# A new order of calls on three engines, from the memory projection to y, in a hybrid decoder layer on eight cores

### What is the reference?

```
xn = rms_norm(x, norm_mix);  mem_n = rms_norm(mem, norm_mem)
proj = xn @ w_in                  # q_a k_a v_a | c_h c_b c_c | q_m
attn = sliding-window attention (8 query heads, 2 kv heads, window 128, ALiBi, sinks)
conv = c_b * (causal width-3 convolution of c_c * c_h)
mem  = cross-attention of 4 heads into 256 memory tokens
y   = x + concat(rms_norm(attn), rms_norm(conv), rms_norm(mem)) @ w_out
out = y + (silu(yn @ w_gate) * (yn @ w_up)) @ w_down       # yn = rms_norm(y, norm_ffn)
```

### Which lines change?

The change removes no instruction and adds none. It reorders calls in the four lists, from the memory projection to y; the FFN's loop is untouched. Piece by piece:

- TensorE: `turn_q(1)` goes behind the first half of the memory projection's second piece; each later `scores` pair stands between the two `turn_probs` ahead of it, and `scores(8, 9)` directly behind b1, ahead of `turn_probs(4)`; `scores(10, 11)` comes ahead of `out_conv(0, 0)`; the transposes of probabilities are spread among the w_out parts; `out_attn(1, 1)` and `turn_y(0, 1)` stand earlier.
- VectorE: `maxima` come in runs with the remainders `low(7)` to `low(10)` behind them; `conv_output` follows `convolve` at once; `low(9)` and `low(10)` stand behind `maxima(9)`.
- ScalarE: the same chains in matching order; the square sums of the memory's first tile and `high(6)` earlier; `square_y` between the halves of `high_y`.
- GpSimd: `fold("attn1")` one place earlier, ahead of `refine("attn0")`.

The core of the diff, TensorE's and VectorE's lists (ScalarE's follows the same pattern):

```diff
                 conv_channels("c0", 6, 1, conv_toks)
                 turn_probs(0)
+                scores(4, 5)
                 turn_probs(1)
-                scores(4, 5)
...
                 conv_channels("b1", B_PIECE, 1, own_toks)
+                scores(8, 9)
+                window_values(0)
+                mean_squares("conv", (4,), MEAN_C, range(T))
                 turn_probs(4)
                 turn_probs(5)
-                scores(8, 9)
-                window_values(0)
+                scores(10, 11)
                 out_conv(0, 0)
-                mean_squares("conv", (4,), MEAN_C, range(T))
+                turn_probs(6)
                 out_conv(1, 0)
-                turn_probs(6)
+                out_conv(0, 1)
                 turn_probs(7)
-                scores(10, 11)
+                turn_probs(8)
+                out_conv(1, 1)
+                window_values(1)
                 mean_squares("attn0", (0,), MEAN_A, (0,))
-                out_conv(0, 1)
-                turn_probs(8)
                 turn_probs(9)
-                window_values(1)
-                out_conv(1, 1)
...
                 maxima(1)
-                low(7)
+                maxima(2)
                 invert(0)
                 invert(1)
-                maxima(2)
                 maxima(3)
+                invert(2)
+                low(7)
...
                 maxima(7)
-                low(10)
+                convolve()
+                conv_output()
+                maxima(8)
+                low_conv()
+                invert(5)
                 invert(6)
-                invert(7)
-                conv_output()
-                low_conv()
-                maxima(8)
                 maxima(9)
                 group_means("conv")
+                low(9)
+                invert(7)
                 invert(8)
+                low(10)
                 invert(9)
...
                 low_mix("pv0", range(0, 4), 0, "attn0")
                 group_means("attn0")
+                maxima(10)
+                low_mix("pv1", range(0, 4), 1, "attn1")
+                maxima(11)
                 low(11)
```

More of the change, by code:

```diff
@@ L714, in _ @@
                 turn_probs(2)
+                scores(6, 7)
                 turn_probs(3)
-                scores(6, 7)
                 turn_km()
@@ L742, in _ @@
                 mean_squares("mem0", (6, 7), MEAN_C, (0,))
-                out_attn(0, 1)
+                out_attn(1, 1)
                 memory_values(1)
                 out_mem(0, 0)
+                mean_squares("mem1", (6, 7), MEAN_C, (1,))
                 out_mem(0, 1)
-                mean_squares("mem1", (6, 7), MEAN_C, (1,))
                 out_mem(1, 0)
-                out_attn(1, 1)
                 turn_y(0, 0)
                 turn_y(1, 0)
+                turn_y(0, 1)
                 out_mem(1, 1)
-                turn_y(0, 1)
                 gate_up(0, 0, "G", 0)
@@ L1009, in _ @@
                 take_kv(1)
+                exps(2)
+                scale_probs(0)
                 square_km()
-                scale_probs(0)
                 scale_probs(1)
                 high(8)
-                exps(2)
+                roots("km")
                 exps(3)
                 scale_probs(2)
-                scale_probs(3)
                 take_pT(0)
                 take_pT(1)
-                roots("km")
-                high(9)
                 exps(4)
                 exps(5)
+                scale_probs(3)
+                high(9)
                 take_pT(2)
@@ L1032, in _ @@
                 split_conv()
+                exps(8)
+                scale_probs(5)
+                exps(9)
+                take_pT(4)
+                roots("conv")
                 scale_probs(6)
                 scale_probs(7)
-                take_pT(4)
+                scale_probs(8)
                 take_pT(5)
-                exps(8)
-                exps(9)
-                roots("conv")
+                take_pT(6)
                 split_mix("pv0", range(0, 4), 0)
-                scale_probs(8)
+                take_pT(7)
+                take_pT(8)
                 scale_probs(9)
                 high(11)
-                take_pT(6)
-                take_pT(7)
-                take_pT(8)
+                split_mix("pv1", range(0, 4), 1)
                 take_pT(9)
@@ L1049, in _ @@
                 exps(10)
-                split_mix("pv1", range(0, 4), 1)
                 exps(11)
+                split_mix("mpv0", range(6, 8), 0)
+                scale_probs(10)
                 high(12)
-                scale_probs(10)
                 scale_probs(11)
-                split_mix("mpv0", range(6, 8), 0)
-                roots("attn1")
+                high(13)
                 take_pT(10)
                 take_pT(11)
+                roots("attn1")
                 roots("mem0")
-                high(13)
                 split_mix("mpv1", range(6, 8), 1)
@@ L1380, in _ @@
                 add("conv", 1, 0, None)
+                add("conv", 0, 1, None)
                 low_mix("pv0", range(0, 4), 0, "attn0")
                 group_means("attn0")
+                maxima(10)
+                low_mix("pv1", range(0, 4), 1, "attn1")
+                maxima(11)
                 low(11)
-                maxima(10)
-                maxima(11)
-                add("conv", 0, 1, None)
+                invert(10)
                 add("conv", 1, 1, None)
-                low_mix("pv1", range(0, 4), 1, "attn1")
-                invert(10)
-                invert(11)
-                low(12)
                 add("attn", 0, 0, "conv")
@@ L1394, in _ @@
                 group_means("attn1")
+                invert(11)
+                low(12)
+                low(13)
+                group_means("mem0")
                 add("attn", 1, 0, "conv")
-                group_means("mem0")
                 add("attn", 0, 1, "conv")
+                add("mem", 0, 0, "attn")
+                group_means("mem1")
                 low_mix("mpv1", range(6, 8), 1, "mem1")
-                add("mem", 0, 0, "attn")
                 add("mem", 0, 1, "attn")
-                low(13)
-                group_means("mem1")
                 add("mem", 1, 0, "attn")
@@ L1409, in _ @@
                 low_y("y0b")
-                low_y("y1b")
                 dve.wait_ge(s.squared, SQUARES.index("y") + 1)
                 mean("y", D)
+                low_y("y1b")
                 low(15)
+                low(16)
                 y_diagonals()
-                low(16)
                 scale_gate(0)
@@ L1494, in _ @@
                 fold("attn0", 0, 4, own(0))
+                fold("attn1", 0, 4, own(1))
                 refine("attn0")
-                fold("attn1", 0, 4, own(1))
                 refine("attn1")
```

34 lines of the change are left out of this document (15 added, 19 removed).

### Where does the old version spend its time?

How to read it: one execution, slowest core, us unless ns; L and a number is a source line. 1 busy time by engine, 2 the same in 40 slices (tenths; PEclk the granted TensorE clock), 3 DMA queues, 4 the chain that set the end, 5 groups by cost and what they waited for, 6 DMA issues and landing times.

```text
span 322.6 us, 4880 instructions; the slowest of 8 cores (318.7 to 322.6 us)
## 1 busy us (share of the span) xinstructions
PE 305.3 (95%) x1993; PEld 271.0 (84%) x1993; DVE 193.8 (60%) x248; ACT 169.6 (53%) x260; POOL 18.2 (6%) x67
## 2 busy tenths in 40 slices
PE   5699999999768999899999999999999999999996
PEld 5488888899545787899898999999999989898984
DVE  1385794895956746856928273655656454546443
ACT  3276787899479962668343443525243343534310
POOL 1001131003012210000000000000000000000000
PEclk9999999999979999999999999999999999999999
DMA  6999994451330332127774544554646473740003
GB/s 133 283 303 344 326 299 149 147 193 53 130 132 2 130 132 96 48 119 262 253 249 150 199 183 166 188 187 157 227 136 256 133 260 130 221 171 2 0 2 130
DMA packets 8950, 53.89 MB, mean 167 GB/s; under 512 B 1120, under 2 KB 1248, under 8 KB 3040
## 3 DMA queue, kind: packets, MB, share of 16 engines
q1 hardware_dynamic: 8928, 53.58, 48.9%
HBM read 52.52 MB, written 1.05 MB: 166 GB/s over the span
## 4 chain that ended last, share of the span: by engine, by line
PE 80%; DVE 8%; ACT 4%; DMA 3%; issue 1%; SPq 1%; POOL 1%; DVEq 0%; ACTq 0%
PE bank L154 25%; PE bank L155 25%; PE bank L156 25%; DMA x_then_y<-in_x 3%; DVE weights_low L1099 2%; PE bank L387 2%; DVE probs L1189 2%; DVE row_max L1194 1%; ACT weights_high L784 1%; ACT probs L908 1%; PE bank L571 1%; PE bank L544 1%; PE bank L558 1%; ACT probs L897 1%; DVE conv_sum L1232 1%
## 5 line engine op out<-in xcount | busy, mean ns | idle before, releaser
L1099 DVE TENSOR_TENSOR weights_low<-weights_raw,weights_high 128x2048 fp32r<-128x2048 f32 x44 | 100.8, 2291 | 45.2 <-ACT weights_high L784 45.2
L784 ACT ACTIVATE weights_high<-weights_raw 128x2048 fp32r<-128x2048 f32 x44 | 83.9, 1914 | 77.2 <-PE bank L156 77.2
L154 PE MATMUL bank<-y_high,weights_high 128*128 128x256 f32 x352 | 99.2, 282 | 0.9 <-DVE y_low L1277 0.9
L156 PE MATMUL bank<-y_high,weights_low 128*128 128x256 f32 x352 | 98.9, 281 | 0.0
L155 PE MATMUL bank<-y_low,weights_high 128*128 128x256 f32 x352 | 98.9, 281 | 0.0
L154 PEld LDWEIGHTS bank<-y_high,weights_high 128*128 128x128 f32 x352 | 66.3, 188 | 1.5 <-issue 1.1
L155 PEld LDWEIGHTS bank<-y_low,weights_high 128*128 128x128 f32 x352 | 66.3, 188 | 0.4
L156 PEld LDWEIGHTS bank<-y_high,weights_low 128*128 128x128 f32 x352 | 66.3, 188 | 0.0
L155 PE MATMUL bank<-weights_low,hid_high 128*128 128x512 f32 x88 | 34.8, 395 | 0.0
L156 PE MATMUL bank<-weights_high,hid_low 128*128 128x512 f32 x88 | 34.8, 395 | 0.0
L154 PE MATMUL bank<-weights_high,hid_high 128*128 128x512 f32 x88 | 34.8, 395 | 0.0
(11 more groups left out here) (203 smaller groups left out, 411.3 us busy)
## 6 DMA issues: line engine op xcount, KB each, us to landing
weights_raw<-in_pieces SPq DMA_DIRECT2D x45, 1024.0 KB, 4.9
mask<-in_masks SPq DMA_DIRECT2D x1, 1536.0 KB, 18.3
weights_raw<-in_pieces SPq DMA_DIRECT2D x4, 256.0 KB, 6.8
mem_rows<-in_mem SPq DMA_DIRECT2D x2, 512.0 KB, 17.7
out<-x_then_y SPq DMA_DIRECT2D x4, 256.0 KB, 2.0
x_then_y<-in_x SPq DMA_DIRECT2D x2, 256.0 KB, 4.6
x_then_y<-in_x SPq DMA_DIRECT2D x1, 512.0 KB, 11.1
halo_rows<-in_x SPq DMA_DIRECT2D x1, 512.0 KB, 14.3
```

Of the source, the lines that this page charges most:

```text
L154: pe.matmul(out, sh, mh, start=start, stop=False)
L156: return pe.matmul(out, sl, mh, start=False, stop=stop)
L784: act.activation(weights(m.wh, i), m.raw[:, i % RAW_SLOTS, :], ACT.Copy).then_inc(s.high_ready, 1)
L1099: dve.tensor_tensor(weights(m.wl, i), m.raw[:, i % RAW_SLOTS, :], weights(m.wh, i), ALU.subtract).then_inc(s.low_ready, 1)
```

### How long did it take before?

| | before |
|---|---|
| median of 3 runs | 322.0 us (321.63 to 323.06) |
| the profiled execution, its own time | 324.51 us |
| its span on the slowest core (core 6) | 322.6 us |
| spans of the eight cores | 318.7 to 322.6 us |
| TensorE busy on core 6 | 305.3 us (95%) |
| VectorE, ScalarE, GpSimd busy | 193.8, 169.6, 18.2 us |
| granted TensorE clock, mean by core | 0.982 to 0.995 |

### What did the forecast say?

TensorE bounds the kernel, stalled by late VectorE: 7.8 us of stalls and 1.4 of slow clock go, 1.7 of waits come, difference 7.5; by TensorE's starts 8.1 to 8.5, taken 8.0. 322.0 - 8.0 = 314.0 us, range 312.4 to 316.8.

### What happened to the run time?

New time over old: 0.9753, so faster.

| | before | after |
|---|---|---|
| median, same chip | 322.53 us (321.63 to 323.21) | 314.49 us (313.70 to 315.25) |
| the profiled execution, its own time | 324.51 us | 314.56 us |
| its spans, eight cores | 318.7 to 322.6 us | 310.2 to 312.5 us |
| last product of b1 to the FFN's first, start to start | 48.32 to 48.36 us | 40.24 to 40.28 us |

The ratio is 0.9753, with an interval of 0.9735 to 0.9770: 8.0 us less (7.4 to 8.5). Forecast were 314.0 us and a gain of 8.0. Some executions of these kernels take several per cent longer, with the cores of one die or of both at a lower granted clock; the times and ratios given are those of the others.

The account below looks back on a forecast made before the run.

Parts of the forecast that it names:

- The late remainders of VectorE as the cause of the stalls: Between convolution channels and FFN, VectorE's low(9) and low(10) delay maxima and conv_output; TensorE's five stalls total 7.8 us.
- The sum: End of b1 to FFN start: 7.8 + 1.4 gone, 1.7 new, difference 7.5; by TensorE's starts 8.1 to 8.5; 8.0 taken.
- the gain holds for the slowest core: Core 0 has the same stall ahead of its FFN 3.7 us earlier, so the 8.0 us gain applies there too.
- The new waits: TensorE: 0.4 for convolution mean squares, 0.1 turn_probs(5), 0.6 scores(10, 11), 0.5 turn_y(1, 0), 0.1 before the FFN.
- `low(9)`: Ends at 90.0, out_conv(0, 0) needs it at 90.1: a thin cover, any later end paid in full.
- The waits ahead of 83 us: A sign of being wrong: new waits there, as low(7) stands at least 2 x 1.71 us later ahead of h1.
- the slower rival: VectorE's group_means("attn0") delays low(11) for out_attn(0, 1); slack 1.8 us, 323.8 if 11.6 us late; chance 0.04.
- ScalarE's: Rival: between 60 and 120 us ScalarE runs 1 us late at each of four hand-overs, half the gain lost, 318; chance 0.11.
- The step on the clock: out_conv(0, 0)'s six products ran at the lower clock after two stalls; 1.2 us, about 1.4 with four small products, recoverable.
- 7.8 + 1.4: Recoverable between b1's end and the FFN: 7.8 us of TensorE's five stalls and 1.4 of slow clock, 9.2 in all.
- The rival of the clock: The clock still falls behind the short waits at 86.6 to 89.0 us, costing 1.4 us, 315.4; chance 0.09.
- the rule of the Trainium skill: Many small idles between matmul groups can swing the clock; by it, 1.1 us of waits within 86.6 to 89.0 leave 6.6.

Follow-up runs that it names:

- experiment 2: TensorE's, ScalarE's and GpSimd's new lists with VectorE's list as in the kernel before; 340.56 us, a single time without a ratio.
- experiment 4: The kernel after, with low(9) and low(10) put back ahead of conv_output on VectorE; 319.71 and 320.64 us, ratio 0.9920.
- experiment 3: Also called low_late: the kernel before, with low(9) and low(10) moved later on VectorE alone, conv_output directly behind maxima(7); 320.85 us, ratio 0.9934.
- low9_twice: The kernel after, with low(9) computed twice on VectorE so that the counted one ends later; 318.62 and 318.85 us, ratio 0.9878.
- keep_clock: The kernel before, with 11 throwaway products on TensorE in the idle time ahead of out_conv(0, 0); 323.06 against 322.69 us, ratio 1.0012.
- swap_y: The kernel after, with turn_y(1, 0) and turn_y(0, 1) exchanged on TensorE; 314.49 us, a single time without a ratio.
- after_again: The kernel after, unchanged, measured once more; 314.76 us, ratio to before 0.9759.
- low10_late: The kernel after, with low(10) behind add(conv, 0, 0) and add(conv, 1, 0) on VectorE; 316.43 us, ratio 0.9805.
- early_scale: swap_y plus earlier scale_probs(5) and exps(8) directly before exps(9) on ScalarE, earlier invert(5) and low(9) on VectorE; 313.86 us, ratio to before 0.9726.
- low10_between: early_scale with low(10) between add(conv, 0, 0) and add(conv, 1, 0) on VectorE; 313.45 us, ratio to before 0.9715.

### Why was the prediction right, and where it was off?

- *The late remainders of VectorE as the cause of the stalls:* the gain needs VectorE's new order (experiment 2), and in the new lists some 5.5 of the 8 us hang on `conv_output` standing ahead of the remainders (experiment 4), forecast as the moved start from 89.81 to 83.7. VectorE's order does not do it alone: like moves in the old lists gave 2.1 us (experiment 3). How much TensorE's, ScalarE's and GpSimd's lists each add is not known.
- *The sum:* counted were 8.1 to 8.5 us from TensorE's starts, 8.0 taken; the stretch gave 8.1 on each core, and the ratio 8.0. The part of the change that lies ahead of b1 is in the ratio and not in the stretch, and the two agree. That the gain holds for the slowest core came true.
- *The new waits:* forecast 0.4, 0.1, 0.6, 0.5 and 0.1; measured 0.66, none, 0.53, 0.51 and none. The 0.26 more at the mean squares come from `conv_output`, which starts 0.23 behind b1 instead of 0.13, and lasts 0.88 instead of the 0.7 that I allowed for it. What held its start was VectorE's own list, as `convolve` ended at 81.75, and not b1. All three waits are where they were put.
- *`low(9)`:* cover forecast 0.1, measured 0.16, and low9_twice shows that what it is later is paid: 2.04 of 2.29 us.
- *The waits ahead of 83 us* that could have come with `low(7)` did not. `low(11)` ended at 103.55 and was needed at 105.38, a slack of 1.8 as counted; the slower rival did not occur, nor did ScalarE's (its shortfall was 0.53 us at one hand-over, not 1 at four).
- *The step on the clock* was booked wrongly. The forecast listed 7.8 + 1.4 as two sums to be recovered. As lost time of TensorE that is right, but keep_clock shows that before, the 1.4 were covered and worth nothing on their own; a slow clock costs time where no other engine's chain covers it, as on core 4 of swap_y below. The total was right because it was counted along the whole new list.
- *The rival of the clock* was weighed by the new idle time alone, and it is not ruled out, only not met here. In the profiles of the kernel after, the same two waits (0.66 and 0.53 us) left the clock at 1.00 on all sixteen cores (after and after_again). But on core 4 of swap_y:

```profile
83.88 0.60 PE L585 MATMUL bank<-cols,mix_sq 128*128 128x1 f32 x4 [0.65 <-POOL mix_sq L1456]
84.34 1.10 PE L544 MATMUL bank<-ident,probs 128*128 128x128 f32 x8
85.97 1.85 PE L533 MATMUL bank<-mem_kT,mem_qT 64*128 64x256 f32 x8 [0.53 <-ACT probs L900]
```

  The scores take 1.85 instead of 1.13 us, the granted clock of 83 to 97 us is 0.88, and the stretch is 1.2 us longer. The same waits stand in low10_late and low9_twice; over these five profiles the scores ran slow on 6 of 40 cores. The fall cost 1.2 us on core 4 of swap_y and 1.75 on two cores of low10_late, against 1.4 in the rival. These rows agree with the rule of the Trainium skill that the prediction weighed ("TensorE: Matmul & The Clock Gate", section "A second HAM failure mode: psum-queue depth-cycling"), for some cores in some executions. That the two short waits brought the fall is likely and not shown: early_scale and low10_between, where the second of them is gone, kept 1.00 from 83 to 97 us on all sixteen cores.
- *Not foreseen:* GpSimd's refinement beside `low(10)`, which delays `out_conv(0, 1)` by some 0.3 us (91.99, where the products ahead end at about 91.7).

### What carries over to other kernels?

When lists of several engines are written by hand, look on the engine that is waited for, for long work that nobody needs yet standing ahead of short work that releases others; here one exchange of places was worth 5.4 of 8 us under the new lists of the others, a like one 2.1 under the old, and reordering the waiting engine alone cost 18. Measure from one fixed point to another, core by core, where the start-up differs: 0.2 us can be read from a stretch when the whole time scatters by 1. And do not add a slow clock's cost to the stalls' as a gain of its own before seeing that no other engine's chain covers it.

### What did the runs show of the hardware that had not been expected?

**GpSimd and VectorE lock each other out.** GpSimd's steps on two columns, both operands in SBUF, take 0.19 to 0.20 us, and 1.73, 2.04 or 2.25 us when they begin while VectorE computes a remainder (2.27 us, two SBUF inputs): they end when it ends. In the fourteen profiles kept here, 358 of GpSimd's two-operand steps begin inside a remainder and more than 0.25 us ahead of its end, and none of them ends before it. In low9_twice two successive steps took 2.25 each beside the two successive remainders. It goes the other way as well. In low_late, core 4, GpSimd and VectorE:

```profile
85.95 0.90 POOL L1457 TENSOR_TENSOR mix_sq<-mix_sq 128x256 f32<-128x256 f32 x1 [11.57 <-ACT mix_sq L937]
```

```profile
86.19 2.82 DVE L1099 TENSOR_TENSOR weights_low<-weights_raw,weights_high 128x2048 fp32r<-128x2048 f32 x1
```

The remainder begins while the fold runs and takes 2.82 instead of 2.28 us. The Trainium skill states this as an exclusive lock on a shared pair of ports, taken by whichever starts first and held for the whole instruction, also for a VectorE instruction with two SBUF inputs against one of GpSimd that reads SBUF ("SBUF — State Buffer", section "SBUF: two separate sides"); these rows agree. That is where the 4.7 us by which GpSimd became busier come from in the main: 2.25 at 88.35, 1.97 at 50.32 and 1.01 at 110.42, each less the 0.2 that such a step takes alone, make 4.6.
